# Hybrid decoder layer on eight cores: row factor of the first norm applied at the evictions, operands split on arrival, other order of the first transfers and units

## The chip, the cores and the metric

The kernel runs on all 8 cores of one Trainium2 chip (trn2), without exchange between them. The metric is the device time of the slowest core in microseconds (us). A core has TensorE (PE; its weight loads are listed as PEld), VectorE (DVE), ScalarE (ACT), GpSimd (POOL) and SyncE (SP), whose queue issues all transfers here.

## The reference

One layer of a decoder over a prompt of 2048 tokens and 8 decoding sequences of 8 tokens, width 1024, all in float32. What the change touches is the first norm and what is made from it:

```
hn  = rmsnorm(x, w_pre_mix)               # x * rsqrt(mean(x*x) + EPS) * w, one factor for each token
z   = hn @ w_in
q_g, k_g, v_g, og_g, lr_g, q_s, k_s, v_s = split(z)
log_a = log_sigmoid(lr_g @ gla_gate_up + gla_gate_b) / 16
# A: gated linear recurrence over q_g, k_g, v_g, log_a; per-head norm; gate silu(og_g)
# B: sliding-window attention over q_s, k_s, v_s, window 128, with sinks
h  += rmsnorm(concat(A, B) @ w_out)       # then SwiGLU feed-forward with norms, then a gated
h  += ...                                 # per-layer embedding; all products are float32
```

## The kernel before

**Tokens.** Each core owns 256 prompt tokens and 8 decoding tokens (N = 264 columns, `OWN`), and holds the 128 tokens ahead of them too for the window (NX = 392 columns). Everything of its own tokens lies with the 1024 features on partitions: `x` is 8 tiles of 128 x 392. For the recurrent state each core also goes through the 14 token tiles ahead of its own (*phase 1*), by itself.

**Units.** The weights come as 106 blocks of 128 x 1024 floats (512 KB), one *unit* each, in a ring of six `w_raw` slots. For exactness a float32 product is done as three products of rounded parts: ScalarE rounds the weights to `wh` (L960), VectorE takes the rest `wl` (L1317), and the same is done for the operand (`xh`, L1034; `xl`, L1379). A unit has eight 128 x 128 blocks, so 24 products (L1751), 392 columns wide in the first two units (zsk, zsv), 264 afterwards. `slot(n)` puts split n + 2, load n + 5, unit n and its eviction into the order. A load n waits until unit n - 6 is done, a unit waits for its splits, for its operand's splits and for the eviction of the earlier group in its bank (banks 5 and 7 in turn here). The first 18 units make z: zsk, zsv, four zsq, two zk, two zq, four units for zv, four zog.

**The first norm.** Squares of x are made half by ScalarE (L1013), half by VectorE (L1353), into `xn`. TensorE sums them over the features with eight products by a constant matrix, 392 columns in plain float32 (L1768). ScalarE takes the root over Ln and Exp (L1020, L1022), VectorE improves it by a Newton step (L1360 to L1365) to the row factor `rs`. VectorE then writes `xn = x * w * rs`, eight tiles (L1370), and both engines split these into `xh` and `xl`.

**Phase 1**, for tile i: `p1a` is a plain float32 product of the tile's tokens `xt_raw` with the key and low-rank weights `klw` (L1799, eight products, two records each). `p1sq` squares the tile in token layout, `xk_raw`, and sums it (ScalarE, L1048); `p1rs` makes two tiles' row factors from that (ScalarE L1042, L1044, then five small VectorE operations, L1389 to L1397). `p1lr` scales the low-rank part into `lr_s` (L1053), `p1b` transposes it (TensorE L1804, then `lr_t` by ScalarE L1058 and VectorE L1412), `p1c` makes the gate's product (L1811), `p1l` three ScalarE operations on it (`soft`, L1062 to L1066), `p1la` three VectorE ones (`la`, `la_h`, `la_l`, L1401 to L1408), `p1d` the sums of decays (TensorE L1817, L1820; ScalarE L1069; VectorE `kt`, L1420). The core's own low-rank part is a plain product `low_rank` (L1774) of `kl_raw` with `xn`; `gate` steps 1 to 4 make its gates (L1785, L1435 to L1444).

**Order.** One list, `ORDER`, written by `schedule()`, is walked by every engine; each engine does its own part of an item and waits by semaphores. A loop over j = 0 to 16 mixes phase 1 (tile j and the later stages of the tiles before it), `UNITS_AT[j]` units and the window attention (`swa`, `swav`, from position 16 on, three positions to a j). Behind it come the recurrence with 28 more products by token tiles (`p2`), and then the output, feed-forward and embedding units. SyncE walks the list too, so a load that must wait holds all later loads. In the list before, the first loads are those of `first` (cols, mean_w, kl_raw and xt of tile 0 in halves, first half of x, xt 1, second half of x, xk 0 and 1, four gate constants, xt 2, and xk 2, which waits for `p1sq` 0); only then weights 0 and 1 follow. The load of xk 4 takes 9 constants and 8 loads of the decoding part along. No unit stands at j = 0 and 1, four at j = 2:

```
UNITS_AT = [0, 0, 4, 1, 1, 1, 3, 1, 1, 0, 0, 2, 1, 1, 1, 0, 1]
```

**Sizes of the first transfers:** cols 22.5 KB, mean_w 64, each half of kl_raw 544, each half of xt 0 256, each half of x 784, a whole xt, xk or weight block 512 KB, the gate constants 288 together.

**Evictions** of z's units: ScalarE for zk, zq, zsq, zsk and zsv (L969, L975, with a constant scale), VectorE for zv and zog (L1325, a plain copy).

Of the kernel before, what the change touches and what calls it, by code (L numbers as in the profile page):

```python
# [25 lines left out]
P = 128  # L26
# [154 lines left out]

RING, LARGE = 6, 3
LEAD = 2
# [7 lines left out]
NORMS = ["X", "M", "F", "P"]  # L191
ADDS = ["M", "P"]
# [22 lines left out]
UNITS_AT = [0, 0, 4, 1, 1, 1, 3, 1, 1, 0, 0, 2, 1, 1, 1, 0, 1]  # L215
# [23 lines left out]
def schedule():  # L239
    add("first")  # L240
    add("klsplit")
    for n in range(2):
        add("load", n)
# [11 lines left out]
    for j in range(len(UNITS_AT)):  # L255
        n = j - Z_AFTER
        if j + 3 < PRE:
            add("p1load", j + 3)
            add("p1loadk", j + 3)
        if j == 0:  # L260
            add("load", 2)
            add("p1a", 0)
            for k in range(KM):
                add("sq", "X", k)
                add("mean", "X", k)
                if k == HB - 1:
# [17 lines left out]
        if n == 0:  # L284
            add("p1b", j)
            add("p1a", j + 1)
        for i in range(UNITS_AT[j]):
            if i:
                beside(3 * j + 1)
            slot(unit, "gate" if unit == 0 else None)  # L290
# [3 lines left out]
        if j == 1:  # L294
            apply_and_split("X")
# [5 lines left out]
        if j < PRE and n:  # L301
            add("p1b", j)
        if 1 <= j and j + 1 < PRE and n:
# [4 lines left out]
        if j == 0:  # L308
            add("split", 0)
        if j == 1:  # L310
            for n in range(1, LEAD):
                add("split", n)
            for n in range(3, RING - 1):
                add("load", n)
# [112 lines left out]
def build(nc, A, O):  # L427
    ctx = ExitStack()
    with ctx:
# [61 lines left out]
        xn = zr("xn", [P, KM, NX])  # L491
# [65 lines left out]
        a_sqx, v_sqx = sem("a_sqx"), sem("v_sqx")  # L557
# [16 lines left out]
        t_lro, a_lro, t_gate, v_ga, a_ga, v_gf = (sem("t_lro"), sem("a_lro"), sem("t_gate"), sem("v_ga"),  # L574
# [37 lines left out]
        def norm_at(name, k):  # L612
            return NORMS.index(name) * KM + k + 1
# [5 lines left out]
        def squared(name, k):  # L619

            return ((a_sqx, v_sqx)[k % 2], k // 2 + 1) if name == "X" else (a_sq, norm_at(name, k) - KM)
# [9 lines left out]
        def t_ms_at(name, k):  # L631

            before = NORMS.index(name) * KM
# [5 lines left out]
        def norm_src(name, k):  # L639
            return {"X": x[:, k, :], "F": x[:, k, OWN]}[name] if name in "XF" else mix[:, k, :]  # L640

        def norm_dst(name, k):
            return xn[:, k, :] if name == "X" else mix[:, k, :]

        def split_src(name, k):
            return xn[:, k, :] if name == "X" else x[:, k, OWN] if name == "P" else mix[:, k, :]
# [1539 lines left out]
```

## Time and profile before

| | |
|---|---|
| time, median of 3 runs | 540.85 us (539.05 to 541.06) |
| the profiled execution's own time | 539.33 us |
| its span on the slowest core (core 1) | 537.5 us (all cores 532.8 to 537.5) |
| granted TensorE clock, by core | 0.968 to 0.978 |
| TensorE busy | 490.2 us, 91% of the span, 3490 products |
| VectorE busy | 312.5 us, 58% |
| ScalarE busy | 258.3 us, 48% |
| GpSimd busy | 55.4 us, 10% |
| read from memory | 82.09 MB, mean 155 GB/s |
| chain that ended last | PE 74%, DVE 12%, ACT 5%, DMA 4%, issue 3% |

A busy time is what an engine worked, whatever waited for it. The chain is followed back from the last instruction, at each step to what released it, and so tells what the end hung on. A granted clock of 1.00 is TensorE's full 2.4 GHz, 0.50 is 1.2 GHz. Matmuls overlap, so the mean time of one is longer than the distance from one to the next: 24 products of 392 columns take 4.29 us at full clock.

### The profile page before, as it was taken

How to read it: one execution, taken by the hardware profiler on the slowest of the kernel's cores; microseconds unless marked ns; L12 is line 12 of the kernel's file. 1: busy time of each engine (PE TensorE's matmuls, PEld its weight loads, DVE VectorE, ACT ScalarE, POOL GpSimd, SP SyncE). 2: the span in 40 equal slices, each digit the busy share in tenths (PEclk: the TensorE clock that was granted, in tenths of full speed). 3: DMA queues.
4: the chain of work that ended last, by engine and by line, in shares of the span. 5: the costliest groups of instructions: out<-in, count | busy, mean ns of one | idle time of the engine just before them, and what ended most of it. 6: DMA issues, size and time to landing. Idle time of an engine off the chain costs nothing.

```text
span 537.5 us, 8873 instructions; the slowest of 8 cores (532.8 to 537.5 us)
## 1 busy us (share of the span) xinstructions
PE 490.2 (91%) x3490; PEld 447.4 (83%) x3490; DVE 312.5 (58%) x574; ACT 258.3 (48%) x516; POOL 55.4 (10%) x76
## 2 busy tenths in 40 slices
PE   4746999999998998998998699999999999999787
PEld 3434889887897887886997599999999999999687
DVE  1275064874675612877965867666666654443784
ACT  2364257666575442122756564544444434444561
POOL 0000000030030503480101100000000000101300
PEclk9966999999999999999999799999999999999899
DMA  7897155643431432342374046555555555555331
GB/s 226 263 308 212 40 196 186 207 156 141 174 118 57 159 119 99 99 137 79 88 251 137 6 157 191 177 182 191 172 188 182 174 191 176 180 186 171 114 110 53
DMA packets 28795, 84.03 MB, mean 156 GB/s; under 512 B 4112, under 2 KB 7088, under 8 KB 28752
## 3 DMA queue, kind: packets, MB, share of 16 engines
q1 hardware_dynamic: 28752, 83.45, 47.7%
q8 instruction: 28, 0.46, 0.3%
q14 instruction: 15, 0.12, 0.1%
HBM read 82.09 MB, written 1.47 MB: 155 GB/s over the span
## 4 chain that ended last, share of the span: by engine, by line
PE 74%; DVE 12%; ACT 5%; DMA 4%; issue 3%; SPq 1%; DVEq 0%; ACTq 0%
PE ps L1751 50%; PE ps L1835 9%; PE ps L1799 6%; DMA xk_raw<-in_x_tok 3%; DVE mix L1370 2%; DVE wl L1317 2%; ACT wh L960 2%; DVE xl L1379 1%; DMA w_raw<-in_w 1%; PE ps L1722 1%; PE ps L1858 1%; DVE la_h L1406 1%; PE ps L1774 1%; PE ps L1871 1%; PE ps L1945 1%
## 5 line engine op out<-in xcount | busy, mean ns | idle before, releaser
L1317 DVE TENSOR_TENSOR wl<-w_raw,wh 128x1024 fp32r<-128x1024 f32 x106 | 131.6, 1244 | 103.7 <-ACT wh L960 103.6
L1751 PE MATMUL ps<-xh,wh 128*128 128x264 f32 (+1 forms) x624 | 180.9, 290 | 8.9 <-DVE xl L1379 8.4
L1751 PE MATMUL ps<-xl,wh 128*128 128x264 f32 (+1 forms) x624 | 179.3, 287 | 0.0
L1751 PE MATMUL ps<-xh,wl 128*128 128x264 f32 (+1 forms) x624 | 179.2, 287 | 0.0
L1751 PEld LDWEIGHTS ps<-xh,wh 128*128 128x128 f32 x624 | 119.0, 191 | 10.6 <-issue 9.4
L960 ACT ACTIVATE wh<-w_raw 128x1024 fp32r<-128x1024 f32 x106 | 111.2, 1050 | 30.6 <-PE ps L1751 22.9
L1751 PEld LDWEIGHTS ps<-xl,wh 128*128 128x128 f32 x624 | 119.0, 191 | 0.1
L1751 PEld LDWEIGHTS ps<-xh,wl 128*128 128x128 f32 x624 | 118.6, 190 | 0.0
L1799 PE MATMUL ps<-klw,xt_raw 128*128 128x272 f32 x224 | 61.0, 432 | 9.0 <-ACT klw L1268 8.0
L1799 PEld LDWEIGHTS ps<-klw,xt_raw 128*128 128x128 f32 x224 | 46.6, 213 | 19.5 <-issue 9.2
L1835 PE MATMUL ps<-kt,xk 128*128 128x256 f32 x224 | 52.9, 391 | 1.6 <-DVE ptl L1427 1.6
L1751 PE MATMUL ps<-gh,wh 128*128 128x264 f32 x176 | 50.1, 285 | 0.0
L1751 PE MATMUL ps<-gh,wl 128*128 128x264 f32 x176 | 50.0, 284 | 0.0
L1751 PE MATMUL ps<-gl,wh 128*128 128x264 f32 x176 | 49.9, 284 | 0.0
L1835 PEld LDWEIGHTS ps<-kt,xk 128*128 128x128 f32 x224 | 42.6, 195 | 7.9 <-issue 1.8
L1751 PEld LDWEIGHTS ps<-gh,wl 128*128 128x128 f32 x176 | 33.2, 188 | 0.0
L1751 PEld LDWEIGHTS ps<-gl,wh 128*128 128x128 f32 x176 | 33.1, 188 | 0.0
L1751 PEld LDWEIGHTS ps<-gh,wh 128*128 128x128 f32 x176 | 33.1, 188 | 0.0
L990 ACT ACTIVATE gh<-gated 128x264 fp32r<-128x264 f32 x22 | 9.3, 424 | 39.7 <-DVE gated L1337 39.7
L896 POOL TENSOR_TENSOR sc<-sc,st 128x1024 f32<-128x1024 f32 x4 | 9.5, 2388 | 151.6 <-DVE st L1524 151.6
L909 POOL TENSOR_TENSOR ssq<-ssq,sq 128x264 f32<-128x264 f32 x6 | 4.5, 758 | 191.4 <-ACT sq L1009 191.4
L987 ACT ACTIVATE gated<-ps 128x264 f32<-128x264 f32 x22 | 8.5, 391 | 24.1 <-PE ps L1751 24.1
(236 smaller groups left out, 575.3 us busy)
## 6 DMA issues: line engine op xcount, KB each, us to landing
w_raw<-in_w SPq DMA_DIRECT2D x106, 512.0 KB, 3.4
xk_raw<-in_x_tok SPq DMA_DIRECT2D x14, 512.0 KB, 6.0
xk<-in_x_tok SPq DMA_DIRECT2D x28, 256.0 KB, 2.6
xt_raw<-in_x_ch SPq DMA_DIRECT2D x13, 512.0 KB, 5.1
x<-in_x SPq DMA_DIRECT2D x2, 784.0 KB, 12.8
kl_raw<-in_w_kl SPq DMA_DIRECT2D x2, 544.0 KB, 6.5
out_y<-x SPq DMA_DIRECT2D x8, 132.0 KB, 1.9
xt_raw<-in_x_ch SPq DMA_DIRECT2D x2, 256.0 KB, 6.9
```

The source lines that it names most:

```text
L896: TT(probs, probs, lane(st[:, 8, :], HEADS).broadcast_to([P, HEADS, P]), ALU.mult).then_inc(p_norm.sem, 1)
L960: A_(wh[n % LARGE][:], w_raw[n % RING], ACT.Copy).then_inc(w_hi, 1)
L987: A_(ta[g.m % 2][:], out, ACT.Tanh, scale=0.5).then_inc(a_tanh, 1)
L990: A_(gh[:, g.m, :], tb[g.m % 2][:], ACT.Copy, scale=0.5).then_inc(a_gh, 1)
L1317: V.tensor_tensor(wl[s][:], w_raw[s], wh[n % LARGE][:].bitcast(f32), ALU.subtract).then_inc(w_lo, 1)
L1370: V.scalar_tensor_tensor(norm_dst(name, k), norm_src(name, k), cols[:, col:col + 1], rs[:, 0:width(name)], ALU.mult, ALU.mult).then_inc(v_ ...
L1379: V.tensor_tensor(split_dst(xl, name, k), split_src(name, k), split_dst(xh, name, k).bitcast(f32), ALU.subtract).then_inc(v_lo, 1)
L1406: V.tensor_copy(la_h[s][:], la[s][:]).then_inc(v_lah, 1)
L1722: mm = MM(ps[:, g.bank, q * GK:q * GK + GK], o[a][:, k, q * P:q * P + P], w[b][:, at * 2 * P:at * 2 * P + 2 * P], start=(first and x_ == 0 ...
L1751: mm = MM(out, w[a][:, at * P:at * P + P], o[b], start=(first and x_ == 0), stop=(last and x_ == 2), skip_group_check=True)
L1799: mm = MM(ps[:, b, 0:KL], xt[:, k * P:k * P + P], klw[:, k, :], start=(k == 0), stop=(k == KM - 1))
L1835: mm = MM(ps[:, 5 + 2 * (c // 2), GK * (c % 2):GK * (c % 2) + GK], xk2[j % XK_RING][:, c * P:c * P + P], kt[:, i, :], start=(i == 0 and c ...
```

## The change

Products are linear in the rows, so the token's factor `rs` can be applied behind a product instead of ahead of it. The change

- splits `x * w` (ScalarE with the column as scale, VectorE with the column in one operation) as soon as x has landed, and drops `apply` of the first norm and its `xn`;
- makes all eight squares on ScalarE into `sqx`; VectorE adds four of them up in each half (`sum`), and TensorE does two products by the constant matrix instead of eight;
- evicts all of z's units on VectorE, with the constant and `rs` (the first of them also waits for rs and for `klw`);
- makes the own low-rank part from `klw` (already multiplied by w) and raw x, and evicts it on VectorE with `rs`;
- reorders the first loads: x without xt 1 between its halves, then weights 0, xt 1, weights 1, xk 0, xk 1, gate constants, xt 2, weights 2, xk 2, xt 3, xk 3, weights 3 to 6;
- writes out j = 0 by hand, with units 0 and 1 and the low-rank product in it, and spreads the other units: none is left over for j = 15 and 16, one comes after the loop.

Core of the diff (semaphores, tile tables and waits that only follow from it are left out):

```
-UNITS_AT = [0, 0, 4, 1, 1, 1, 3, 1, 1, 0, 0, 2, 1, 1, 1, 0, 1]
+UNITS_AT = [0, 1, 1, 1, 1, 1, 2, 1, 1, 1, 1, 1, 1, 1, 1, 0, 0]
...
     add("klsplit")
-    for n in range(2):
-        add("load", n)
+    add("load", 0)
+    add("p1load", 1)
+    add("load", 1)
+    add("p1loadk", 0)
+    add("p1loadk", 1)
+    add("gateload")
+    add("p1load", 2)
+    add("load", 2)
+    add("p1loadk", 2)
...
             add("p1loadk", j + 3)
+            if j == 0:
+                add("load", 3)
         if j == 0:
-            add("load", 2)
             add("p1a", 0)
-            for k in range(KM):
-                add("sq", "X", k)
-                add("mean", "X", k)
-                if k == HB - 1:
-                    add("p1a", 1)
+            for h in range(2):
+                for k in range(HB * h, HB * h + HB):
+                    add("sp", "X", k)
+                if h:
+                    add("split", 0)
+                for k in range(HB * h, HB * h + HB):
+                    add("sq", "X", k)
+                    add("sum", "X", k)
+            add("unit", 0)
+            add("split", 1)
+            add("p1a", 1)
+            add("mean", "X", 0)
+            add("mean", "X", 1)
+            add("root", "X")
             add("p1sq", 0)
             add("p1sq", 1)
             add("p1rs", 0)
-        if j == 1:
-            add("root", "X")
+            add("p1lr", 0)
+            add("gate", 0)
+            add("evict", 0)
+            add("gprep")
+            add("unit", 1)
+            add("p1b", 0)
+            add("evict", 1)
+            add("split", 2)
+            for n in range(4, 7):
+                add("load", n)
+            unit = 2
+            continue
...
         if j == 1:
-            add("gprep")
+            add("p1sq", 2)
+            add("split", 3)
...
-        if j == 1:
-            apply_and_split("X")
...
# ScalarE, large parts of the operand
+                if name == "X":
+                    act.wait_ge(x_in[k // HB], 16)
+                    A_(xh[:, k, :], x[:, k, :], ACT.Copy, scale=cols[:, W_PRE + k:W_PRE + k + 1]).then_inc(a_hi, 1)
+                    return
# VectorE, evictions
-                    if u.kind in ("zv", "zog"):
+                    if u.kind in Z_SCALE:
                         dve.wait_ge(unit_done, n + 1)
-                        V.tensor_copy(z[:, ZV + m, :] if u.kind == "zv" else og[:, m, :], out).then_inc(ev[g.bank], 1)
+                        if n == 0:
+                            dve.wait_ge(v_newt, 3)
...
+                        V.scalar_tensor_tensor(to, out, Z_SCALE[u.kind], r_, ALU.mult, ALU.mult).then_inc(ev[g.bank], 1)
...
+            def sum_squares_x(k):
+                h, i = k // HB, k % HB
+                if i == 0:
+                    return
+                dve.wait_ge(*squared("X", k))
+                wait(dve, v_sumx, 3 * h + i - 1)
+                V.tensor_tensor(sqx[:, HB * h, :], sqx[:, HB * h, :], sqx[:, k, :], ALU.add).then_inc(v_sumx, 1)
...
# VectorE, small parts of the operand
+                if name == "X":
+                    V.scalar_tensor_tensor(xl[:, k, :], x[:, k, :], cols[:, W_PRE + k:W_PRE + k + 1],
+                                           xh[:, k, :].bitcast(f32), ALU.mult, ALU.subtract).then_inc(v_lo, 1)
+                    return
...
# VectorE, gate step 0
+                if s == 0:
+                    dve.wait_ge(t_lro, 1)
+                    dve.wait_ge(v_newt, 3)
+                    V.scalar_tensor_tensor(lr_own[0:LOW_RANK, :], ps[0:LOW_RANK, 4, 0:N], -0.5, rs[0:LOW_RANK, OWN],
+                                           ALU.mult, ALU.mult).then_inc(v_lro, 1)
...
# TensorE
             def low_rank():
-                pe.wait_ge(v_nm, KM)
+                for h in range(2):
+                    pe.wait_ge(x_in[h], 16)
+                pe.wait_ge(a_klw, HB)
+                pe.wait_ge(v_klw, HB)
                 for k in range(KM):
-                    mm = MM(ps[0:LOW_RANK, 4, 0:N], kl_raw[:, k, GK:KL], xn[:, k, OWN], start=(k == 0),
+                    mm = MM(ps[0:LOW_RANK, 4, 0:N], klw[:, k, GK:KL], x[:, k, OWN], start=(k == 0),
```

## Rows read from the trace of the kernel before

**Rows 1.** Busy time by stage; columns named in its own first line.

```profile
core 1: us, PE busy (x) PEld busy (x) DVE busy (x) ACT busy (x) POOL busy (x), PEclk, DMA share, GB/s
0.00:22.50 22.50, 13.11 (x43) 9.51 (x44) 4.67 (x17) 6.59 (x12) 0.20 (x4) 1.00 0.83 253
22.50:29.00 6.50, 2.24 (x7) 0.88 (x5) 1.11 (x6) 2.87 (x8) 0.00 (x0) 1.00 0.84 216
29.00:39.00 10.00, 5.18 (x13) 4.05 (x14) 7.87 (x14) 6.50 (x15) 0.00 (x0) 0.50 0.99 315
39.00:43.00 4.00, 1.59 (x7) 1.00 (x5) 4.00 (x9) 2.73 (x7) 0.00 (x0) 0.93 0.87 192
43.00:52.80 9.80, 7.21 (x17) 5.26 (x18) 5.11 (x14) 4.20 (x11) 0.00 (x0) 0.50 0.77 260
52.80:73.40 20.60, 19.93 (x122) 17.11 (x121) 4.82 (x6) 5.91 (x10) 0.00 (x0) 1.00 0.27 90
73.40:190.00 116.60, 112.59 (x738) 96.88 (x737) 71.39 (x175) 68.76 (x187) 16.23 (x25) 1.00 0.45 152
```

**Rows 2.** The chain that ended last, to 130 us: start us, us, what.

```profile
5.83 14.92 DMA xk_raw<-in_x_tok
...
22.32 6.87 DMA w_raw<-in_w
...
42.73 0.35 DVE la L1401
...
43.89 0.29 DVE lr_t L1412
...
45.01 0.16 DVE tok_stat L1397
...
53.81 4.29 PE ps L1751 x24
...
73.59 2.90 PE ps L1751 x24
...
77.81 3.67 PE ps L1799 x16
```

**Rows 3.** Timeline of TensorE: start us, us, line and operation, idle before and releaser.

```profile
7.97 5.84 PE L1799 MATMUL ps<-klw,xt_raw 128*128 128x272 f32 x16 [7.97 <-ACT klw L1268]
...
21.63 2.80 PE L1768 MATMUL ps<-xn,mean_w 128*128 128x392 f32 x8
...
33.82 0.55 PE L1811 MATMUL ps<-gate_r,lr_t 96*128 96x256 f32 x1 [8.16 <-DVE gate_r L1665]
```

**Rows 4.** Timelines of VectorE and of SyncE's queue, same columns.

```profile
14.64 1.04 DVE L1353 TENSOR_TENSOR xn<-x 128x392 f32<-128x392 f32 x2 [3.65 <-DMA x<-in_x]
19.47 1.04 DVE L1353 TENSOR_TENSOR xn<-x 128x392 f32<-128x392 f32 x2 [3.78 <-DMA x<-in_x]
...
28.15 0.64 SPq L791 DMA_DIRECT2D head_w<-in_head_w  x1
...
40.47 0.90 SPq L724 DMA_DIRECT2D w_raw<-in_w  x2
```

**Rows 5.** Groups by line and shape, to 60 us: xcount | busy us, mean ns.

```profile
L1370 DVE SCALAR_TENSOR_TENSOR xn<-x,cols,rs 128x392 f32<-128x392 f32 x8 | 4.8, 620 | 0.0
...
L1034 ACT ACTIVATE xh<-xn 128x392 fp32r<-128x392 f32 x8 | 4.0, 525 | 2.3 <-DVE xn L1370 2.3
...
L1317 DVE TENSOR_TENSOR wl<-w_raw,wh 128x1024 fp32r<-128x1024 f32 x3 | 3.7, 1223 | 2.7 <-ACT wh L960 2.7
L960 ACT ACTIVATE wh<-w_raw 128x1024 fp32r<-128x1024 f32 x3 | 3.1, 1047 | 1.3 <-DMA w_raw<-in_w 1.3
```

**Rows 6.** DMA issues, 20 to 50 us: count, KB each, median us to landing.

```profile
w_raw<-in_w SPq DMA_DIRECT2D x6, 512.0 KB, 7.4
```

**Rows 7.** Timeline of VectorE: an operation that reads a bank of 264 columns.

```profile
77.31 0.49 DVE L1435 TENSOR_SCALAR mix<-ps,cols 128x264 f32<-128x264 f32 x1
```

**Rows 8.** Who TensorE waited for, 73.4 to 190 us: total, times, longest.

```profile
PE ps L1929 <- ACT sc L1152: 1.2, 1, 1.2
PE ps L1871 <- DVE sc L1501: 1.0, 1, 1.0
```

More of the change, by code:

```diff
@@ L180 @@
 NU = len(UNITS)
+Z_SCALE = {"zk": 1.0, "zq": SCALE_G, "zsk": 1.0, "zsv": 1.0, "zsq": SCALE_S, "zv": 1.0, "zog": 1.0}
 RING, LARGE = 6, 3
@@ L289, in schedule @@
                 beside(3 * j + 1)
-            slot(unit, "gate" if unit == 0 else None)
+            slot(unit)
             unit += 1
@@ L300, in schedule @@
         beside(3 * j + 1)
-        if j < PRE and n:
+        if j < PRE:
             add("p1b", j)
-        if 1 <= j and j + 1 < PRE and n:
+        if 1 <= j and j + 1 < PRE:
             add("p1a", j + 1)
@@ L307, in schedule @@
         beside(3 * j + 2)
[L308 to L314, printed above, removed]
     for spot in sorted(window):
@@ L631, in t_ms_at @@
         def t_ms_at(name, k):
-            before = NORMS.index(name) * KM
+            if name == "X":
+                return 2
+            before = 2 + APPLIED.index(name) * KM
             return before + (2 if k == KM - 1 else 1) if name == "P" else before + k + 1
@@ L776, in step @@
                         sp.dma_start(x[:, ks, :], A["x"][:, ks, :]).then_inc(x_in[h], 16)
-                        if h == 0:
-                            p1load(1)
-                    for i in range(2):
-                        p1loadk(i)
+                elif what == "gateload":
                     for dst, src in gate_loads:
                         sp.dma_start(dst, src).then_inc(gates_in, 16)
-                    p1load(2)
-                    p1loadk(2)
                 elif what == "p1load":
@@ L1018, in root @@
                 act.wait_ge(t_ms, t_ms_at(name, KM - 1))
-                wait(act, v_nm, i * KM)
+                if name == "M":
+                    act.wait_ge(*evicted(GROUPS[("zog", 3)]))
+                    act.wait_ge(v_lro, 1)
+                elif name != "X":
+                    act.wait_ge(v_nm, (i - 1) * KM)
                 A_(lnb[:, 0:n], ps[:, mean_bank(name), 0:n], ACT.Ln, bias=cols[:, C_EPS:C_EPS + 1]).then_inc(a_root, 1)
@@ L1643, in step @@
                     evict(*a)
-                elif what == "sq" and a[0] == "X":
-                    if a[1] % 2:
-                        squares_x(a[1])
+                elif what == "sum":
+                    sum_squares_x(a[1])
                 elif what == "root":
@@ L1757, in mean_square @@
                 out = ps[:, mean_bank(name), 0:n]
+                if name == "X":
+                    pe.wait_ge(v_sumx, 3 * (k + 1))
+                    MM(out, mean_w[:], sqx[:, HB * k, :], start=(k == 0), stop=(k == 1), skip_group_check=True
+                       ).then_inc(t_ms, 1)
+                    return
                 if k == 0 and name != "X":
@@ L1767, in mean_square @@
                 pe.wait_ge(*squared(name, k))
[L1768 removed]
+                MM(out, mean_w[:], sq_out(name, k)[:, 0:N], start=(k == 0 and name != "P"),
                    stop=(k == KM - 1), skip_group_check=True).then_inc(t_ms, 1)
             def low_rank():
[L1772 removed]
+                for h in range(2):
+                    pe.wait_ge(x_in[h], 16)
+                pe.wait_ge(a_klw, HB)
+                pe.wait_ge(v_klw, HB)
                 for k in range(KM):
[L1774 removed]
+                    mm = MM(ps[0:LOW_RANK, 4, 0:N], klw[:, k, GK:KL], x[:, k, OWN], start=(k == 0),
                             stop=(k == KM - 1))
```

56 lines of the change are left out of this document (23 added, 33 removed).

## The prediction

> **What bounds the kernel now.** I began with the busy time by stage [rows 1], to see which engine fills each stage. From 52.8 us to the end TensorE is busy almost all the time: 19.9 of 20.6 us, then 112.6 of 116.6 us up to 190. Before 52.8 us it isn't: some 29 of 52.8 us, and from 29 to 39 us and from 43 to 52.8 us at the lower of its two clock levels (granted 0.50, 1.2 GHz). So whatever comes out of the first 53 us comes off the end, as long as the work behind it keeps TensorE filled. The chain that ended last [rows 2] says what holds it up there. It runs over a token-tile transfer (14.9 us), the first weight transfer (6.9 us), then VectorE's norm and splits, and only at 53.81 us does the first weight unit run (24 products, 4.29 us). TensorE's own rows [rows 3] show a wait of 8.16 us until 33.8 us on VectorE's row factor and gate split. Two things cause this: the weight loads stand in SyncE's queue behind a token load that waits for ScalarE's squares (the weight load is issued at 22.3 us), and the operands of a unit can only be split after the norm, between 33.7 and 42.7 us, eight applies and eight splits on VectorE.
>
> **My yardstick** is unit 4, which starts at 73.59 us [rows 2]; by then both kernels must have done the same large pieces: p1a of tiles 0 to 3, the low-rank product, units 0 to 3.
>
> **The change, part by part.** *Transfers.* Sizes are known from the code. Before, 2470 KB were queued up to the first half of x, which landed at 14.6 us, and 3766 KB up to the second, 19.5 us [rows 4]; 4278 KB (first token tile) at 20.8 us. Now the second half of x ends at 3254 KB, weights 0 at 3766 KB, xt of tile 1 at 4278 KB, weights 1 at 4790 KB. Read on the same curve: x at 17.5, weights 0 at 19.5, weights 1 at 21.9 us.
>
> *Operands on arrival.* ScalarE does four xh copies (pitch about 0.43 us; the rows give 0.53 us each, overlapping [rows 5]) and four squares from 14.6 to 18.0 us, four copies to 19.7, the split of weights 0 (1.05 us) to 20.7, four squares to 22.4, the split of weights 1 to 23.4. VectorE does four xl (of an apply's shape and operands, 0.62 us each, some 0.54 from start to start), three sums (two products of this shape took 1.04 us [rows 4]) to 19.0, four xl to 21.2, the wl of weights 0 (1.22 us) to 22.4, three sums to 24.0, wl of weights 1 to 25.2. So unit 0 can start at about **22.5 us** instead of 53.8. The applies of the norm (8 x 0.62 us) are gone from VectorE, and six of eight mean products from TensorE (eight records, two to a product, took 2.8 us [rows 3], so two products take 1.4 us).
>
> *TensorE from there.* It has been idle since the first p1a, 13.8 [rows 3] to 22.5 us. In the kernel before, after an idle stretch of the same length (8.16 us) the products ran at 0.50 from 33.8 to 39 us [rows 1, 3]. I take the same: half speed for 5.5 us, so unit 0 costs 4.29 + 2.7 = 7.0 us. Then p1a of tile 1 3.67 (at full clock [rows 2]), means 1.4, low-rank product 3.67 (sixteen records as in a p1a), unit 1 4.29: 22.5 + 20.0 = **42.5 us**. The low-rank product no longer waits for the norm: its weights and x have landed. It hides the root (two ScalarE passes over 392 columns, 1.1 us, then three VectorE ones of about 0.6), p1sq of tiles 0 and 1 (1024 columns like a weight split's, 1.05 us and a read of 0.2 each) and the five small steps of p1rs, which end at 39.8 us; the eviction of unit 0 needs the root and ends by 40.8 us, before unit 2 needs its bank. If the low-rank product weren't there, about 2 us of that would be bare.
>
> *First hole.* The split of weights 2 stands on ScalarE behind p1b of tile 0, whose transpose stands behind unit 1. So 0.4 us for the transpose and its copy, 1.05 and 1.22 us for the split: unit 2 starts 2.7 us after unit 1, at 45.2 us, ends at 48.1; p1b and p1a of tile 2 end at 51.9 us.
>
> *Second hole.* SyncE's queue now stands still from 29 us: token tile 2 waits for p1sq of tile 0, which ScalarE reaches only behind the root, at 37 us. Behind it are xt and xk of tile 3 and weights 3 to 6. The six weight loads issued between 20 and 50 us landed after 7.4 us in the median [rows 6]; weights 3 are issued at 38.4 us behind three tiles and land at 46 to 47.5 us. ScalarE then does split 3 (to 48.5), the three softs of tile 0 (1.2), split 4, p1sq of tile 3 and p1b of tile 1 (52.2); VectorE's split 4 ends at 51.7, eviction 2 0.45, then la, la_h, la_l and lr_t, 1.45 us together from 42.73 to 44.18 [rows 2]: 53.6 us. TensorE goes on at 53.6, 1.7 us after it ended. Small products 0.6, unit 3 2.9, p1b 0.1, p1a 3.67, small products 0.6: unit 4 at **61.5 us**, 12.1 us earlier than 73.6.
>
> *Moved past the queue.* Token tile 4's load now pulls the 17 small loads behind it at about 46 us instead of 28; they took SyncE 12.3 us, from 28.15 until the next weights at 40.47 [rows 4], so xt and xk of tile 5 are issued at 59 us and land by 66; p1a 5 needs them after 70 and p1sq 5 runs at 66 with 1.5 us to spare. I cost that at nothing; without that cover it would cost its lateness directly.
>
> *Evictions.* Ten evictions go from ScalarE, where nothing waited for the room, to VectorE with the row factor. The nearest VectorE row, which reads a bank of the same 264 columns, took 0.49 [rows 7], the apply with a row factor 0.62 for 392 columns, so by columns 0.42; I take 0.45, ends 0.42 and 0.62. More important is the wait: VectorE now stands still until the unit ends, with la, la_h, la_l, lr_t and every second step five small p1rs queued behind it, for which the next p1c waits. After the unit there is p1a of 3.67 us, and 0.45 + 2.45 (la to the last p1rs, 42.73 to 45.17 [rows 2]) = 2.9 us fit under it. Not so in the two window tiles, where scores follow (TensorE already waited 1.0 us for them [rows 8]): 0.45 us more each, 0.9 together. The other moved units (one each at steps 9 and 10, one of the last after the loop) fill or leave the same TensorE time: nothing, between -1 and +1.5.
>
> **Sum.** 12.1 - 0.9 = 11.2 us off the profiled execution's 539.33, which is 528.1; that execution lies 1.5 under the median of 540.85, so **529.7 us**.
>
> **Bounds.** Start of unit 0: transfers may land 1 us earlier or 2 later. Clock after the idle stretch: 0 to 3.5 us. Second hole: 0 (weights 3 in time) to 5 us (they take half as long again as the median). First hole: 2.4 to 2.9.
>
> **Rivals.**
> 1. *The clock doesn't fall* between 13.8 and 22.5 us, since p1a 0 was itself paced by loads without a fall, and the level held for over 4 us after 24.4 us [rows 1, 3]. Then unit 0 takes 4.29: 527.0 us, to 525.3 if the second hole closes too. Chance 0.10. Against it: the same length of idleness did bring it down before.
> 2. *The clock falls again in the holes.* From 39 to 43 us TensorE was busy 1.6 of 4 us and the grant fell again at the end [rows 1]; the first hole is 2.7 us with 0.2 of work in it. Half speed for 5.5 us costs 2.7, up to twice, less the 1.7 of the second hole that it absorbs; a late weights 3 costs as much. 531 to 536 us, centre 533. Chance 0.17. From 73.4 to 190 us, with 4 us of idleness in pieces of at most 1.2 us [rows 1, 8], the grant stayed 1.00, which speaks against it for shorter holes.
> 3. *Given back*: steps 3 to 14 were paced by VectorE's and ScalarE's chains rather than by TensorE, and the lead melts; 538.5 to 543. Against it: 96% busy there. Chance 0.06. The change not doing what it says is part of this: unit 0 would have to be held by something I have not seen.
> 4. *Slower: VectorE's evictions.* In each of twelve steps from 3 to 14, the chain after the unit's end (2.9 us) would have to outgrow p1a's 3.67 us by over 1.15 us on average, that is, last over 4.8 us, for 11.2 + 2.7 us to be lost. With the window's scores it does so in four steps, not in twelve. If it lasted 5.0 everywhere: 12 x 1.3 = 16 us, 545 us. For it: VectorE goes from 61% busy in this stretch to 65% and stands idle-waiting besides. Chance 0.07.
>
> On rival 2 the Trainium skill ("TensorE: Matmul & The Clock Gate", section "A second HAM failure mode: psum-queue depth-cycling") says that frequent short idle pieces between groups of products make the clock swing between its levels; by that rule the result would lie at the far end of rival 2. The trace of 73.4 to 190 us, at 1.00, disagrees for holes of its size.
>
> On rival 4 the Trainium skill ("TensorEngine Tiling (Array Packing)", section "PSUM Bottleneck") advises using both ScalarE and VectorE to empty the banks. By that rule moving all of them to one engine speaks for rival 4; no row of before shows that arrangement for these units, only for zv and zog.
>
> **How the numbers follow.** Forecast 0.60, rivals 0.10, 0.17, 0.06, 0.07. Faster by over 0.5% (2.7 us, about what a measurement of this kernel can tell from no change) is the forecast and rivals 1 and 2: 0.87; same 0.06, slower 0.07. The range takes in rivals 1 and 2 and the bounds: 525.0 to 536.0.
>
> **What would show it.** Right: the first L1751-type product near 22.5 us; granted clock 0.5 in its first 5 to 6 us; TensorE without work for 2 to 3 us after unit 1; unit 4 near 61.5 us; the stretch of 116 us behind it no more than 1 to 2 us longer. Wrong: unit 0 beyond 26 us; more clock falls before 60 us; waits of lr_t on every step; TensorE's waits for VectorE in steps 3 to 14 growing by over 5 us in total.

## The result and the profile after

The changed kernel takes **532.57 us** (median of four runs, 531.06 us the fastest), the kernel before 540.17 us (four runs): a ratio of 0.9855, 95% interval 0.9835 to 0.9874, so 7.6 us less. The forecast of 529.7 us had the sign and the way right and took 3 us too much off. The profiled execution took 532.75 us, its span is 530.9 us (before 539.33 and 537.5).

In many executions, of whatever kernel, some cores ran at a lower clock (one of the four above took 555.45 us; the ratio leaves it out), so below I compare mean spans of the cores whose mean granted clock was above 0.96, each kernel with the kernel before in the same series. The changed kernel, in two separate series, gave 527.49 us (28 cores, standard error 0.44) and 526.53 us (48 cores, 0.28), against 535.26 and 534.95 before: 7.8 and 8.4 us less.

Busy time by stage of the slowest core after, to be held against [rows 1]:

```profile
core 3: us, PE busy (x) PEld busy (x) DVE busy (x) ACT busy (x) POOL busy (x), PEclk, DMA share, GB/s
0.00:17.00 17.00, 6.93 (x16) 4.98 (x16) 3.81 (x16) 5.03 (x9) 0.20 (x4) 1.00 0.80 222
17.00:23.40 6.40, 0.00 (x0) 0.00 (x0) 6.05 (x11) 6.40 (x14) 0.00 (x0) 0.68 0.98 336
23.40:29.50 6.10, 6.10 (x19) 6.10 (x20) 2.69 (x4) 1.18 (x2) 0.00 (x0) 0.50 0.65 224
29.50:44.00 14.50, 14.50 (x68) 10.54 (x66) 3.81 (x11) 4.70 (x12) 0.00 (x0) 1.00 0.26 67
44.00:46.60 2.60, 0.39 (x3) 0.20 (x2) 2.08 (x3) 2.44 (x5) 0.00 (x0) 1.00 1.01 265
46.60:51.00 4.40, 4.40 (x23) 4.40 (x24) 0.39 (x1) 1.45 (x3) 0.00 (x0) 0.61 0.99 277
51.00:64.10 13.10, 11.80 (x69) 10.20 (x68) 8.02 (x20) 7.61 (x18) 0.00 (x0) 1.00 0.88 267
64.10:170.00 105.90, 100.75 (x649) 86.60 (x648) 65.94 (x156) 63.23 (x165) 10.40 (x8) 1.00 0.46 159
```

Dense work of TensorE begins at 23.4 us, where it began at 52.8. The two idle stretches ahead of unit 0 have become one, which ends at 23.4. Units run at 0.50 twice: in unit 0, as forecast, and again from 46.6 to 51 us, which the forecast did not have. The chain that ended last, against [rows 2]:

```profile
22.13 1.23 DVE wl L1328
23.40 7.36 PE ps L1784 x24
30.77 3.67 PE ps L1840 x16
34.43 1.33 PE ps L1793 x4
...
36.93 2.09 ACT xk_raw L1062 x4
...
40.90 11.32 DMA w_raw<-in_w
...
53.33 1.22 DVE wl L1328
...
56.05 0.30 DVE lr_t L1441
...
57.01 2.91 PE ps L1784 x24
...
64.30 2.90 PE ps L1784 x24
```

From the split of weights 0 (to 23.36 us) it goes over TensorE's own work, then over p1sq (36.93), the transfer of weights 4 (11.32 us from its issue at 40.90) and VectorE's part of their split (53.33), behind which la to lr_t stand, to the product that needs lr_t. Unit 4, the yardstick, starts at 64.30 us instead of 73.59. TensorE's timeline has the holes, against [rows 3]:

```profile
23.40 0.69 PE L1784 MATMUL ps<-xh,wh 128*128 128x392 f32 x1 [6.66 <-DVE wl L1328]
...
44.80 0.36 PE L1852 MATMUL ps<-gate_r,lr_t 96*128 96x256 f32 x1 [0.78 <-DVE lr_t L1441]
46.59 0.55 PE L1784 MATMUL ps<-xh,wh 128*128 128x264 f32 x1 [1.44 <-DVE wl L1328]
...
56.39 0.39 PE L1852 MATMUL ps<-gate_r,lr_t 96*128 96x256 f32 x1 [1.30 <-DVE lr_t L1441]
...
89.60 1.14 PE L1912 MATMUL ps<-zsk,z 64*128 64x256 f32 x8 [1.30 <-DVE sc L1535]
...
154.75 0.39 PE L1852 MATMUL ps<-gate_r,lr_t 96*128 96x256 f32 x1 [1.21 <-DVE lr_t L1441]
```

The first unit waits for wl, the first hole (44.02 to 46.59 us, with one product in it) ends with weights 2's split, the second (1.30 us) with lr_t. The last two rows stand in the window tiles and in a late step; they become important below.

SyncE's queue of the changed kernel, and ScalarE's row for the weights behind it:

```profile
15.19 0.59 SPq L745 DMA_DIRECT2D w_raw<-in_w  x1
38.00 0.33 SPq L756 DMA_DIRECT2D xk_raw<-in_x_tok  x1
...
49.52 1.06 ACT L976 ACTIVATE wh<-w_raw 128x1024 fp32r<-128x1024 f32 x1 [3.02 <-DMA w_raw<-in_w]
```

The two issues follow each other on that queue and are 22.8 us apart; the waits of SyncE give 22.2 us of it to one wait for ScalarE's p1sq. Behind it stood three tiles and weights 3 to 6. So weights 3 came at 49.5 us and weights 4 at 52.2, and ScalarE stood idle for 3.02 us ahead of the first.

**Where the time stands, by landmarks.** Mean start over the eight cores, us, of an operation that both kernels have:

| operation | before | after | difference |
|---|---|---|---|
| unit 0 | 51.94 | 23.01 | -28.9 |
| gate product, right behind unit 4 | 74.92 | 64.97 | -10.0 |
| scores of the first window tile | 91.04 | 81.11 | -9.9 |
| last p1b transpose | 166.49 | 158.04 | -8.5 |
| recurrence (`p2`) begins | 178.62 | 170.51 | -8.1 |
| recurrence ends | 249.34 | 241.54 | -7.8 |

Ten microseconds are won by 75 us, and 2.2 are given back by the end of the recurrence, 1.5 of them between the scores and the last p1b. On the slowest cores alone it is 9.3 and 6.6 us (463.9 us from unit 4 to the end before, 466.6 after). A repetition of the changed kernel had the gate product at 63.86 us, 11.1 earlier.

One thing in the recurrence is not the change's. Between 187 and 203 us the clock falls on some cores, in both kernels. Core 3 (it fell) and core 0 (it didn't) of the changed kernel:

```profile
core 3: us, PE busy (x) PEld busy (x) DVE busy (x) ACT busy (x) POOL busy (x), PEclk, DMA share, GB/s
190.00:197.00 7.00, 7.00 (x46) 5.70 (x45) 2.10 (x6) 1.89 (x7) 0.72 (x1) 0.76 0.22 77
...
core 0: us, PE busy (x) PEld busy (x) DVE busy (x) ACT busy (x) POOL busy (x), PEclk, DMA share, GB/s
190.00:197.00 7.00, 7.00 (x38) 6.28 (x37) 1.09 (x3) 1.53 (x5) 3.31 (x4) 1.00 0.39 114
```

Where it fell the recurrence took 72.3 to 73.2 us, where it held 70.6 to 70.9. It fell on two of eight cores before, on three in the changed kernel and on four in its repetition, so this alone moves a mean over eight cores by some 0.2 us for each core that falls.

### The profile page after: what moved, and what is told of

Its sections match the earlier page's. It is cut to its first block, busy times and chain, and to the rows that moved or that the text cites. A ratio compares the mean times of both kernels' runs of the same rounds, so it can differ in the third digit from the quotient of the medians.

```text
span 530.9 us, 8856 instructions; the slowest of 8 cores (524.6 to 530.9 us)
## 1 busy us (share of the span) xinstructions
PE 485.5 (91%) x3478; PEld 445.5 (84%) x3478; DVE 313.1 (59%) x579; ACT 255.8 (48%) x509; POOL 55.3 (10%) x76
## 4 chain that ended last, share of the span: by engine, by line
PE 72%; DVE 10%; ACT 8%; DMA 5%; issue 3%; SPq 1%; DVEq 0%; ACTq 0%
PE ps L1784 49%; PE ps L1876 9%; PE ps L1840 5%; DMA x<-in_x 2%; DMA w_raw<-in_w 2%; ACT wh L976 2%; DVE wl L1328 2%; PE ps L1806 2%; PE ps L1755 1%; PE ps L1899 1%; DVE mix L1395 1%; ACT sc L1155 1%; DMA xk<-in_x_tok 1%; DVE la_h L1435 1%; DVE xl L1408 1%
## 5 line engine op out<-in xcount | busy, mean ns | idle before, releaser
L1784 PE MATMUL ps<-xh,wh 128*128 128x264 f32 (+1 forms) x624 | 182.8, 293 | 17.2 <-DVE wl L1328 8.6
L1784 PEld LDWEIGHTS ps<-xh,wh 128*128 128x128 f32 x624 | 120.6, 193 | 19.6 <-DVE wl L1328 9.4
L1784 PEld LDWEIGHTS ps<-xl,wh 128*128 128x128 f32 x624 | 120.5, 193 | 0.1
L1784 PEld LDWEIGHTS ps<-xh,wl 128*128 128x128 f32 x624 | 120.1, 192 | 0.0
L1840 PE MATMUL ps<-klw,xt_raw 128*128 128x272 f32 x224 | 56.8, 409 | 9.8 <-DMA xt_raw<-in_x_ch 9.8
L1840 PEld LDWEIGHTS ps<-klw,xt_raw 128*128 128x128 f32 x224 | 43.7, 200 | 18.6 <-issue 9.8
```

Source lines behind the costliest of these rows:

```text
L1784: mm = MM(out, w[a][:, at * P:at * P + P], o[b], start=(first and x_ == 0), stop=(last and x_ == 2), skip_group_check=True)
L1840: mm = MM(ps[:, b, 0:KL], xt[:, k * P:k * P + P], klw[:, k, :], start=(k == 0), stop=(k == KM - 1))
```

## The experiments

Theory T: the 3 us between forecast and result have three causes. The first hole, the 2.6 us behind unit 1, brings the clock down again on some cores; the queue that stands still until p1sq makes weights 3 and 4 late; and the even spread of units and VectorE's evictions cost more behind unit 4 than the nothing and the 0.9 us that I wrote. Rivals: the loss comes from one place alone (the loads that moved, or VectorE's evictions, the prediction's rival 4), or the early order hardly matters because the lead melts anyway. Figures for whole kernels are the mean span as defined above.

| kernel | mean span, us (cores, standard error) | to before, same series |
|---|---|---|
| changed kernel, its own profile series | 527.49 (28, 0.44) | -7.8 |
| e12_after, the same again | 526.53 (48, 0.28) | -8.4 |
| e1_split2 | 526.93 (46, 0.38) | -7.9 |
| e2_p1sq | 525.43 (34, 0.24) | -9.4 |
| e3_both | 524.23 (38, 0.26) | -10.6 |
| e4_fill | 525.37 (16, 0.64) | -9.5 |
| e5_before_dve | 536.65 (38, 0.29) | +1.4 |
| e6_before_loads | 538.28 (20, 0.26) | +3.0 |
| e7_old_loads | 532.22 (43, 0.33) | -3.0 |
| e8_old_units | 526.10 (32, 0.49) | -9.2 |
| e9_best | 522.03 (48, 0.18) | -12.9 |
| e10_best_fill | 520.33 (40, 0.19) | -14.6 |
| e11_double | 528.34 (48, 0.27) | -6.6 |

The kernel before stood at 534.85 (62 cores) for e1 to e4, 535.26 (58) for e5 to e8, 534.95 (76) for e9 to e12.

**The first hole: e1_split2.** Step j = 0 of the changed kernel, the split of weights 2 ahead of unit 1:

```
             add("gprep")
+            add("split", 2)
             add("unit", 1)
             add("p1b", 0)
             add("evict", 1)
-            add("split", 2)
```

> The changed kernel (532.6 us) with the split of weights 2 put into the order ahead of unit 1 instead of behind p1b of tile 0, nothing else. Theory (what is left is holes in TensorE's work, and the clock that falls in them): the hole of 2.7 us behind unit 1 shrinks to the transpose's chain, under 1.2 us, the granted clock no longer falls between 44 and 51 us on any core, and the end comes 2.5 to 3.5 us earlier: 529 to 530 us. Rival (the lead is taken back later by VectorE's evictions and chains in steps 3 to 14): the hole closes but the end stays at 532 to 533 us.

The gain is nearly nothing: 526.93 us, between the two values of the unchanged kernel, and the gate product starts at 64.22 us. The wl wait at 44 us is gone, but TensorE's timeline shows a larger one further on:

```profile
54.30 0.39 PE L1852 MATMUL ps<-gate_r,lr_t 96*128 96x256 f32 x1 [3.36 <-DVE lr_t L1441]
```

The second hole has grown from 1.30 to 3.36 us, since lr_t stands on VectorE behind the splits of the late weights; and in that hole or right behind it four cores fell to 0.50, between 53 and 59 us. Closing one hole of a chain moved its wait to the next thing that was late.

**The standing queue: e2_p1sq.** The squares that free the token buffer ahead of the root:

```
             add("mean", "X", 1)
+            add("p1sq", 0)
+            add("p1sq", 1)
             add("root", "X")
-            add("p1sq", 0)
-            add("p1sq", 1)
```

> The changed kernel with the squares of token tiles 0 and 1 put ahead of the root in ScalarE's order. Theory (SyncE's queue stands still from 16 to 38 us because the load of token tile 2 waits for squares that stand behind the root, so weights 3 come at 49 us): the queue goes on at about 27 us, the wait for weights 3 goes, the second hole (up to 1.3 us, behind p1a of tile 2) closes, the end comes 0.5 to 1.5 us earlier: 531 to 532 us. Rival (the hole is ScalarE's own chain, not the transfer): the queue goes on earlier but the hole stays, 532.6 us.

Measured: 525.43 us, 9.4 below the kernel before where the changed one had 7.8 and 8.4, so 1.0 to 1.6 us better, with a joint error of some 0.5. SyncE's queue goes on 13 us earlier than above (38.00):

```profile
14.63 0.60 SPq L745 DMA_DIRECT2D w_raw<-in_w  x1
25.06 0.33 SPq L756 DMA_DIRECT2D xk_raw<-in_x_tok  x1
```

The second hole is gone; the first stays, with the clock falling in it on some cores.

**Both: e3_both.** The two edits together.

> Both moves together. Theory of holes: they add up, 3 to 5 us earlier than the changed kernel: 528 to 529.5 us, no granted clock under 1.00 after unit 0. Rival (lead taken back in steps 3 to 14): 532 us.

524.23 us, 10.6 below the kernel before: 2.2 to 2.8 us better than the changed kernel, a little under the 3 to 5 us that I expected, and the gate product at 61.19 us instead of 63.9 to 65.0. After unit 0 every core kept 1.00 up to unit 4. So e1's edit, worth nothing alone, brings another 1.2 us (joint error 0.35) once the weights behind it are in time. In the changed kernel itself the cores tell what the fall costs. The hole has the same length on all eight, and in it or at its end the clock fell on five and held on three. A core of each kind, the same 4.4 us:

```profile
core 0: us, PE busy (x) PEld busy (x) DVE busy (x) ACT busy (x) POOL busy (x), PEclk, DMA share, GB/s
...
46.60:51.00 4.40, 4.40 (x29) 3.97 (x28) 2.95 (x4) 4.17 (x10) 0.00 (x0) 1.00 0.99 285
...
core 1: us, PE busy (x) PEld busy (x) DVE busy (x) ACT busy (x) POOL busy (x), PEclk, DMA share, GB/s
...
46.60:51.00 4.40, 4.40 (x27) 4.36 (x27) 0.53 (x1) 1.59 (x3) 0.00 (x0) 0.70 0.98 293
```

Unit 2 took 3.2 us on the three cores that kept it and 4.5 to 4.7 (mean 4.63) on the five others, each from its first product's start to its last one's end: the fall cost 1.4 us where it happened, 0.9 in the mean of the eight. The gate product starts at 63.1, 63.8 and 63.9 us on the three and at 64.4 to 67.1 (mean 65.8) on the five, 2.2 us later, but 0.7 of that was there when unit 2 began (45.3 and 46.0 us). The Trainium skill ("TensorE: Matmul & The Clock Gate", section "A second HAM failure mode: psum-queue depth-cycling") says that frequent small idle pieces between groups of products make the clock swing; this trace disagrees for the waits of at most 1.3 us from 64.1 to 170 us, where the grant stayed at 1.00, while one single hole of 2.6 us brought it down on five of eight cores.

**The idle stretch ahead of unit 0: e4_fill and e10_best_fill.** Fourteen products whose results nobody reads, behind the first p1a (e10 uses the constant matrix in place of `xt[:, 0:P]`):

```
+                    if i == 0:
+                        for _ in range(14):
+                            MM(ps[:, 3, 0:KL], xt[:, 0:P], klw[:, 0, :], start=True, stop=True)
```

> The changed kernel with 14 further plain float32 products of 272 columns (klw by the first token tile, into a bank that nobody reads before it is written anew) behind p1a of tile 0, so that TensorE isn't idle until unit 0. Theory (unit 0 runs at half clock because of the idleness before it): granted clock stays 1.00 from the first p1a on, unit 0 takes 4.3 instead of 7.2 us, the end comes 2.0 to 3.0 us earlier: 529.6 to 530.6 us. Rival (the low clock there isn't caused by idleness, or the time is covered by the root): unit 0 still at 0.50, or the end unchanged, 532.6 us.

> The same with 14 further plain float32 products (mean_w by klw, into a bank that is written anew before it is read) between the first p1a and unit 0. If the low clock in unit 0 is the price of idleness: grant 1.00 there, the low-rank product starts 2.5 us earlier than without, the end 2 to 2.7 us earlier on undisturbed cores: 520 to 521.5. Rival: the time is taken back behind the low-rank product, since the weights and tokens then come late by as much: under 1 us gained. A second thing to look at: whether cores are brought to a grant of 0.81 more often than without.

e4: 525.37 us, from 16 cores and with a wide error (0.64); the low-rank product began at 32.2 us on two cores, 34.84 in the mean of the changed kernel. e10, against e9, is the clear one: 520.33 to 522.03 us, so 1.7 us (joint error 0.3), with the low-rank product at 32.10 instead of 34.30. The windows of e10 show why:

```profile
core 2: us, PE busy (x) PEld busy (x) DVE busy (x) ACT busy (x) POOL busy (x), PEclk, DMA share, GB/s
17.00:23.40 6.40, 6.23 (x29) 4.98 (x28) 5.95 (x11) 6.40 (x13) 0.00 (x0) 1.00 1.00 324
23.40:29.50 6.10, 6.10 (x33) 5.67 (x32) 1.94 (x3) 2.51 (x5) 0.00 (x0) 1.00 0.97 311
```

TensorE is busy ahead of unit 0, the grant stays at 1.00, and 33 products fit where 19 did. The fall ahead of unit 0 costs about 2.2 us there and 1.7 at the end (I had expected 2 to 2.7).

**VectorE's evictions: e5_before_dve and e11_double.** The kernel before with five kinds of evictions moved to VectorE (the row factor is multiplied in there as well, so it stands in these values twice and they are no longer the reference's; the work is the same):

```
+                    if u.kind in ("zk", "zq", "zsq", "zsk", "zsv"):
+                        dve.wait_ge(unit_done, n + 1)
...
+                        V.scalar_tensor_tensor(to, src, scale, r_, ALU.mult, ALU.mult).then_inc(ev[g.bank], 1)
```

> The kernel before with one edit: the evictions of zsk, zsv, zsq, zk and zq go from ScalarE to VectorE, as a product with the row factor, like in the changed kernel (the factor is then in twice, so these values are not the reference's). Theory (VectorE's evictions cost little): 0 to 1.0 us more than before, 540 to 541.2 us. Rival 4 of the prediction in small (they hold up la, lr_t and the scores in every step): 3 us and more, 543 us or over.

+1.4 us, error 0.4: VectorE's evictions cost something, but a tenth of the 16 us of rival 4. The traces say where most of it lies. From the first window scores to the last p1b it took 75.77 us, 75.45 before: 0.3. Ahead of unit 4 TensorE waits 0.6 us longer for la_l, on every one of the eight cores; the kernel before and e5:

```profile
73.08 0.39 PE L1820 MATMUL ps<-la_h,later_r 128*128 128x256 f32 x1 [0.68 <-DVE la_l L1408]
...
73.37 0.38 PE L1819 MATMUL ps<-la_h,later_r 128*128 128x256 f32 x1 [1.28 <-DVE la_l L1407]
```

That fits what the prediction described, VectorE's la chain late behind an eviction, but in step 3, behind four units in a row. And in e5's profiled execution the clock fell in the recurrence on three of the six cores counted, on two of eight before; at 1.7 us a fall this makes 0.4, which is not the evictions'. Second, the changed kernel with each of these evictions done twice:

```
+                        if u.kind not in ("zv", "zog"):
+                            V.scalar_tensor_tensor((ssq, sq[0], sq[1])[n % 3][:, 0:w_], out, Z_SCALE[u.kind], r_, ALU.mult, ALU.mult)
                         V.scalar_tensor_tensor(to, out, Z_SCALE[u.kind], r_, ALU.mult, ALU.mult).then_inc(ev[g.bank], 1)
```

> The changed kernel with each of the ten moved evictions done twice on VectorE (the first time into scratch tiles): ten more operations of 0.42 to 0.55 us. If VectorE's evictions are nearly free (theory): 0 to 1 us later than the changed kernel, 527.5 to 528.5 as the mean span of undisturbed cores. If they set the pace (rival 4): 4.5 us or more, 532.

+1.8 us over e12, error 0.4. Ten extra operations of 0.42 or 0.57 us are 4.5 us of VectorE's time; under half of it shows in the span. Their durations, from VectorE's timeline of the changed kernel (I had taken 0.45, from [rows 7]):

```profile
44.69 0.57 DVE L1346 SCALAR_TENSOR_TENSOR zsv<-ps,rs 128x392 f32<-128x392 f32 x1
...
54.47 0.42 DVE L1346 SCALAR_TENSOR_TENSOR z<-ps,rs 128x264 f32<-128x264 f32 x1
```

**The control: e12_after.** The changed kernel again, in the series of e9 to e11.

> The changed kernel itself once more, beside the three above on the same chip. If the cores' spans are comparable between chips: mean span of undisturbed cores 527.5 within 0.8 us, some 7.5 us under the kernel before; rival: another chip moves it by more, and the comparisons with the earlier runs don't hold to a microsecond.

526.53 us, 0.96 below its first value with a joint error of 0.5: differences of under a microsecond between series are not read here.

**The order of the transfers: e6_before_loads and e7_old_loads.** The kernel before, with weights 0 and 1 ahead of the first token tiles and weights 2 ahead of token tile 2:

```
+                    load(0)
+                    load(1)
                     for i in range(2):
                         p1loadk(i)
...
                     p1load(2)
+                    load(2)
                     p1loadk(2)
```

> The kernel before with its first loads in another order alone: weights 0 and 1 ahead of token tiles 0 and 1, weights 2 ahead of token tile 2. Theory (both the transfers and the norm kept unit 0 late): ScalarE's split of weights 0 no longer waits until 29.2 us, the root comes about 4 us earlier, TensorE's wait of 8.2 us shrinks to about 4, and the end comes 2.5 to 4.5 us earlier: 536 to 538 us, some half of the change's gain. Rival (the change's gain is all in the order of transfers): 532 to 533 us. Rival (transfers don't matter without the split on arrival): 540 us.

My theory said 2.5 to 4.5 us less; it was 3.0 us **more**. Unit 0 began at 55.23 us, 51.94 before. The chain that ended last goes through the token tiles:

```profile
8.71 14.90 DMA xk_raw<-in_x_tok
...
24.80 5.49 DMA xk_raw<-in_x_tok
```

and ScalarE's timeline shows what held split 0, though its weights had long been there:

```profile
30.32 1.06 ACT L1048 ACTIVATE xk_raw<-xk_raw 128x1024 f32<-128x1024 f32 x1 [2.15 <-DMA xk_raw<-in_x_tok]
...
31.53 1.04 ACT L960 ACTIVATE wh<-w_raw 128x1024 fp32r<-128x1024 f32 x1
```

In that kernel's order ScalarE's split stands behind p1sq of tile 2, so it waits for a token tile whichever transfer comes first, and the weights only made that tile later (the first token tile landed at 23.6 us, 20.8 before). The converse, the changed kernel with the old order of transfers:

```
-    add("load", 0)
-    add("p1load", 1)
-    add("load", 1)
     add("p1loadk", 0)
     add("p1loadk", 1)
     add("gateload")
     add("p1load", 2)
-    add("load", 2)
+    for n in range(3):
+        add("load", n)
     add("p1loadk", 2)
```

with xt of tile 1 between the halves of x again.

> The changed kernel with transfers in the old order as far as it goes: xt 1 between the halves of x, then xk 0, xk 1, gate constants, xt 2, and only then weights 0, 1 and 2. Theory: weights 0 land at 25 to 27 us instead of 20, unit 0 starts at 27.5 to 29.5 instead of 23 us, and the end is 4 to 6 us later than the changed kernel's 532.6: 536.5 to 538.5 us. Rival (the root and the chains behind it set the time, not unit 0): under 2 us later, 534.5 us at most.

532.22 us, about 5 us worse than the changed kernel. TensorE's timeline has unit 0 five microseconds later (mean 28.12 instead of 23.01), now behind an idle stretch of 13.30 us:

```profile
28.42 0.69 PE L1785 MATMUL ps<-xh,wh 128*128 128x392 f32 x1 [13.30 <-DVE wl L1329]
```

So weights ahead of tokens, alone, cost 3.0 us; all the rest of the change without the new order of transfers wins 3.0; both together win 7.8 to 8.4: each needs the other.

**The spread of the units: e8_old_units and e9_best.** The changed kernel with the old counts behind j = 0; and the best of all, e3 with the old counts from j = 6 on:

```
-UNITS_AT = [0, 1, 1, 1, 1, 1, 2, 1, 1, 1, 1, 1, 1, 1, 1, 0, 0]
+UNITS_AT = [0, 0, 2, 1, 1, 1, 3, 1, 1, 0, 0, 2, 1, 1, 1, 0, 1]   (e8)
+UNITS_AT = [0, 1, 1, 1, 1, 1, 3, 1, 1, 0, 0, 2, 1, 1, 1, 0, 1]   (e9)
```

> The changed kernel with the units behind j = 0 spread as before (UNITS_AT = [0, 0, 2, 1, 1, 1, 3, 1, 1, 0, 0, 2, 1, 1, 1, 0, 1]): unit 2 waits behind p1a of tile 2, whose products then fill the first hole. Theory of holes: TensorE's work behind unit 1 goes on without the 2.7 us, the clock doesn't fall there, and the end is 0.5 to 2.5 us earlier than the changed kernel: 530 to 532 us. Rival (the even spread was worth having, since steps 9 and 10 without a unit leave TensorE waiting for the other engines): 534 us or more.

> The changed kernel with the three moves that each paid or should pay: split of weights 2 ahead of unit 1, squares of token tiles 0 and 1 ahead of the root, and the units from step 6 on spread as before (UNITS_AT = [0, 1, 1, 1, 1, 1, 3, 1, 1, 0, 0, 2, 1, 1, 1, 0, 1]). By the mean span of undisturbed cores (changed kernel 527.5 us, the first two moves together 524.2): if the even spread costs 1.2 us between the first window scores and the last transpose of phase 1, as the stages of the earlier runs say, it gives 522.5 to 523.5 and that stretch is 75.5 to 76 us long; rival: the spread had nothing to do with it, 524.2 and 76.9 us.

The stretch from the first window scores to the last p1b holds the same work in all of these. It is 75.45 us before; 75.77 in e5, 75.78 in e8, 75.76 in e9, 75.75 in e10; 76.93 in the changed kernel, 76.94 in e12 and e1, 76.93 in e3, 76.97 in e7; and 77.75 in e11. These steps are clean: 0.3 us for VectorE's evictions, 1.2 for the even spread, 0.8 more for evictions done twice. As a whole e8 was 0.8 to 1.4 us better than the changed kernel (9.2 against 7.8 and 8.4, joint error some 0.6), e9 2.2 better than e3; of that, 1.2 is this stretch, and the rest is of the size by which two series differ.

What I had expected of e8, that the products of p1a of tile 2 would fill the first hole and the clock hold, did not pay. The gate product began at 65.24 us, no earlier than in the changed kernel. The hole had moved behind p1a, where TensorE now waited for lr_t, 3.0 to 4.7 us on five cores, and on these five the clock fell, between 50 and 57 us:

```profile
PE ps L1852 <- DVE lr_t L1441: 4.0, 2, 3.2
```

(total, times and longest on the slowest core, from 26 to 66 us). So all of e8's gain is the later stretch. There the late wait for lr_t, which the changed kernel had as 1.21 us, is back at what it was before the change; the kernel before and e9:

```profile
162.54 0.39 PE L1811 MATMUL ps<-gate_r,lr_t 96*128 96x256 f32 x1 [0.43 <-DVE lr_t L1412]
...
149.40 0.39 PE L1852 MATMUL ps<-gate_r,lr_t 96*128 96x256 f32 x1 [0.43 <-DVE lr_t L1441]
```

This one wait is 0.8 of the 1.2 us; the other 0.4 stand in no wait of over 0.25 us. My reading, from the order: in each step with a unit, the unit's split and eviction stand ahead of la to lr_t, and steps 9 and 10 without a unit gave that chain room to catch up.

e9 took 526.32 us (median) against 539.88 us before in its series, ratio 0.9745 (0.9723 to 0.9767); e10 took 523.42 us, ratio 0.9709 (0.9687 to 0.9731). Both beat the kernel before and the changed one, whose ratio in that series was 0.9845 (0.9820 to 0.9869).

## Why the prediction was right, and where it wasn't

- **What bounds the kernel** held: what came out of the first 53 us, 10 us, came off the end less 2.2.
- **Transfers and operands.** Unit 0 at 22.5 us: measured 23.40 on the slowest core, 23.01 in the mean, held by wl of weights 0 as worked out. Within a microsecond.
- **Half clock ahead of unit 0.** 7.0 us taken, 7.36 measured. Rival 1 is false; but its argument, that p1a 0 ran without a fall, was itself mistaken (last section).
- **To the end of unit 1.** 42.5 us forecast, 43.8 measured; 0.9 of the difference is unit 0's later start, 0.4 its length.
- **First hole.** 2.7 us forecast, 2.8 measured, with the cause as stated. That the clock would stay up through it was the step that failed: **rival 2** (0.17) came true on five of eight cores. Its price was 1.4 us where it happened, 0.9 in the mean of the cores; I had put 2.7. Its centre of 533 us is where the result came out, but that is luck, since at this price it makes a third of the 3 us.
- **Second hole.** 1.7 us forecast, 1.30 measured, but as the remainder of two errors: the slow unit 2 filled part of it, and weights 3 came at 49.5 us, not 46 to 47.5, weights 4 at 52.2. The queue stood from 16 us to 38, not from 29 to 37; on its release eight transfers were issued within 5 us, and weights 4 took 11.3 us, not the median's 7.4 [rows 6].
- **Moved past the queue.** Costed at nothing, and rightly: between 66 and 166 us TensorE's waits on the slowest core are for VectorE and ScalarE, none for a transfer.
- **The yardstick.** The gate product behind unit 4 was forecast at 61.5 + 2.9 = 64.4 us. The mean of the cores was 64.97 and, on repetition, 63.86. That it agrees is in part luck: the cores on which the clock held, as forecast, are at 63.6, the five others at 65.8, and the slowest at 67.1. And the 73.59 us from which I subtracted is the slowest core of before; that core's gate product is at 76.4, the mean of the eight at 74.92. I compared a forecast made of durations common to all cores with the laggard, and so counted **1.5 us too much**. This is the mis-sized term: 12.1 us, measured 10.0 and 11.1 in the mean, 9.3 from slowest core to slowest core.
- **Evictions.** 0.9 us forecast, in the two window tiles. That place shows 0.3, in one of the two (the scores' wait of 1.30 us, 0.96 before). e5 as a whole cost 1.4 and e11 1.8, each with an error of 0.4; 0.6 of e5's is the longer wait ahead of unit 4, 0.4 the clock in the recurrence. So the size came out near for another reason than mine: 0.3 where I put 0.9, and 0.6 where I put nothing. Rival 4 (0.07) is false: doubling the work costs 1.8 us, not 16.
- **Moved units.** Costed at nothing, -1 to +1.5; measured 1.2. "Fill or leave the same TensorE time" was true of TensorE's products (465 records in that stretch before and after) and left out VectorE's chain to lr_t. The measured value lies inside the bound, near its upper end.
- **Sum.** Forecast 12.1 - 0.9 - 0 = 11.2 us. Measured, by the landmarks: 10.0 at the gate product, less 1.5 in the stretch with the window tiles (0.3 evictions, 1.2 spread), less some 0.7 behind the last p1b and in the recurrence, is 7.8. The last term the forecast did not have; 0.2 of it is one more core with a fallen clock, the rest is not traced to a cause.

What stays open: the other 0.5 us of that term, what brings the clock down in the recurrence on some cores, and what decides on which cores it falls in a hole of 2.6 us. That the applies and six mean products were dropped was not tried by itself.

## What to carry to other kernels

When a stall goes, list everything that is then late, in order, and close the items together: e1's edit was worth nothing alone and 1.2 us beside e2's. An order of transfers and an order of instructions are one decision; moving weights ahead of tokens cost 3 us where the engine's program still asked for the tokens first. The price of an event is read on the stretch where it happens: cores with and without a fallen clock were 2.2 us apart at a later landmark, and 0.7 of it was older than the fall. Compare a forecast landmark with the mean of the cores, not with the one core that the page shows, and leave gaps in a spread of work where a second engine's chain catches up.

## What the runs showed of the hardware

The granted clock reads 1.00 during the very first p1a, but the products did not run at the upper level. Groups by shape of the changed kernel, 12 to 14 us:

```profile
L1840 PE MATMUL ps<-klw,xt_raw 128*128 128x272 f32 x5 | 2.5, 661 | 0.0
```

and of the kernel before, from 34.4 to 38 us, where the grant is 0.50 [rows 1], and then from 18 to 21 us:

```profile
L1799 PE MATMUL ps<-klw,xt_raw 128*128 128x272 f32 x8 | 3.8, 661 | 0.0
...
L1799 PE MATMUL ps<-klw,xt_raw 128*128 128x272 f32 x14 | 3.4, 392 | 0.0
```

The same product takes 661 ns in the stretch with 0.50 and 392 at 1.00, and the first p1a has the 661. By these durations it ran at the lower level, 1.2 GHz, though the row says 1.00. In the kernel before, the first p1a began there too and rose within itself, from 8 to 11 us and then from 12.2 to 13.8:

```profile
L1799 PE MATMUL ps<-klw,xt_raw 128*128 128x272 f32 x7 | 3.5, 680 | 8.0 <-ACT klw L1268 8.0
...
L1799 PE MATMUL ps<-klw,xt_raw 128*128 128x272 f32 x8 | 2.1, 403 | 0.0
```

So it says nothing on whether the clock holds in gaps, which is what rival 1 leaned on; early in a run the product's duration is to be trusted, not the row. By the Trainium skill ("TensorE: Matmul & The Clock Gate", section "What's actually happening") the throttled state is the default and activity releases it; the durations here agree with it.

One hole of 2.6 us, in the same kernel and the same execution, brought the clock down on five cores and not on three. The fall ahead of unit 0 cost 2.2 us of the stretch behind it (low-rank product at 34.30 us, 32.10 with the filler), the one in the hole 1.4 (unit 2: 3.2 and 4.6 us), the one in the recurrence 1.7 (70.6 to 70.9 and 72.3 to 73.2 us).
